# Retention in chunks of 256 tokens, output projection by halves, and panels to the ring slot whose last use comes first

### What is the reference?

```python
def _retention_block(q, k, v, state, log_g):
    L = q.shape[1]
    idx = jnp.arange(L, dtype=jnp.float32)
    diff = idx[:, None] - idx[None, :]
    decay = jnp.where(diff >= 0.0, jnp.exp(log_g[:, None, None] * jnp.maximum(diff, 0.0)), 0.0)
    scores = jnp.einsum("bqhd,bkhd->bhqk", q, k) * decay[None]
    inner = jnp.einsum("bhqk,bkhe->bqhe", scores, v)
    q_dec = jnp.exp(log_g[None, :] * (idx[:, None] + 1.0))
    cross = jnp.einsum("bqhd,bhde->bqhe", q, state) * q_dec[None, :, :, None]
    k_dec = jnp.exp(log_g[None, :] * (L - 1.0 - idx[:, None]))
    new_state = (jnp.exp(log_g * L)[None, :, None, None] * state
                 + jnp.einsum("bkhd,bkhe->bhde", k * k_dec[None, :, :, None], v))
    return inner + cross, new_state
...
    proj = h @ w_in
    q, k, v, g, b_gate, c_gate, x_in, gate_ret, gate_conv = jnp.split(proj, SPLIT_POINTS, axis=-1)
...
    y_ret = (jax.nn.silu(g) * o) @ w_o_ret
...
    merged = jax.nn.sigmoid(gate_ret) * y_ret + jax.nn.sigmoid(gate_conv) * y_conv
    return merged @ w_out + b_out, s_new, hist_new
...
        x = _layer_norm(ALPHA * x + g_t * mix, ln1_g[l], ln1_b[l])
        h2 = x * (1.0 + sc_c) + sh_c
        ffn, fh_new = _conv_ffn(h2, ...)
        x = _layer_norm(ALPHA * x + g_c * ffn, ln2_g[l], ln2_b[l])
```

### What does the change do?

A prompt pass is cut into two retention chunks of 256 tokens. The scores of a head then cover 6 blocks of 128x128 in place of 10, and so does their product with v. R2 becomes two tasks: the first makes the chunk's state product ahead of its outputs, VectorE updates the state and ScalarE copies it to bf16, and the second task's outputs use that copy. Passes 0 and 4, which start from zero, now have products with a state in their second chunk. Projection tasks stand between the two tasks.

E becomes one task for each half of the columns, and from pass 1 to 6 all blocks of the first half come before the second half. The order of the norm tasks behind E changes with it. At the start, the norm of the sample tokens and of the prompt blocks is interleaved with the first modulation panels; GpSimd waits for the constants at MA and no longer before its first task; the loads of the sample states are issued behind the panel stores of the start, and one load of parameters moves to R1 of head 3. A new panel goes to the ring slot whose panel is used last earliest in ORDER, where it went to the slot filled longest ago.

```diff
-            self.Lr = 512
+
+            self.chunks = [(0, 256, seq), (256, 256, seq)]
+            self.Lr = 256
...
-        return rb if self.smp else [0, 4, 7, 9][rb]
+        return rb if self.smp else [0, 2, 3, 5][rb]
+
+    def chunk(self, ci):
+
+        return [rb for rb, x in enumerate(self.rb) if x[0] == ci]
+
+    def fresh(self, ci):
+
+        return self.zero and ci == 0
...
-            ("R2", P, 0), ("V", P, (2, 0)), ("V", P, (2, 1)), ("YS", before, 2), ("YS", before, 3), ("ON", P, 0), ("C", P, 2),
-            ("OT", P, 0), ("R1", P, 1), ("SG", P, (2, 0)), ("SG", P, (2, 1)), ("YR", before, (0, 4)), ("C", P, 3),
-            ("R2", P, 1), ("Q", P, 2), ("ON", P, 1), ("V", P, (3, 0)), ("V", P, (3, 1)), ("OT", P, 1), ("Q", P, 3),
-            ("SG", P, (3, 0)), ("SG", P, (3, 1)), ("R1", P, 2), ("C", P, 4), ("R2", P, 2), ("C", P, 5), ("ON", P, 2), ("C", P, 6),
-            ("OT", P, 2), ("R1", P, 3), ("R2", P, 3), ("C", P, 7)]
+            ("R2", P, (0, 0)), ("V", P, (2, 0)), ("R2", P, (0, 1)), ("V", P, (2, 1)), ("YS", before, 2), ("YS", before, 3), ("C", P, 2),
+            ("ON", P, 0), ("OT", P, 0), ("R1", P, 1), ("SG", P, (2, 0)), ("SG", P, (2, 1)), ("YR", before, (0, 4)), ("R2", P, (1, 0)),
+            ("C", P, 3), ("R2", P, (1, 1)), ("Q", P, 2), ("V", P, (3, 0)), ("ON", P, 1), ("V", P, (3, 1)), ("OT", P, 1),
+            ("R1", P, 2), ("Q", P, 3), ("R2", P, (2, 0)), ("SG", P, (3, 0)), ("R2", P, (2, 1)), ("C", P, 4), ("SG", P, (3, 1)),
+            ("ON", P, 2), ("OT", P, 2), ("R1", P, 3), ("C", P, 5), ("R2", P, (3, 0)), ("C", P, 6), ("R2", P, (3, 1)), ("C", P, 7)]
...
-    for X in (SMP, P):
-        order += [("AS", X, b) for b in range(X.nb)] + [("AR", X, 0)]
-    for X in (SMP, P):
-        for b in range(X.nb):
-            order += [("AN", X, b), ("AT", X, b)]
-    order += [("M", P, i) for i in range(8)] + [("MA", P, 0)]
+    order += [("AS", SMP, 0), ("AR", SMP, (0, 1)), ("AN", SMP, 0), ("M", P, 0), ("M", P, 1), ("AT", SMP, 0)]
+    for b in (0, 2):
+        order += [("AS", P, b), ("AS", P, b + 1), ("AR", P, (b, 2)), ("M", P, b + 2), ("AN", P, b), ("M", P, b + 3), ("AT", P, b), ("AN", P, b + 1),
+                  ("AT", P, b + 1)]
+    order += [("M", P, 6), ("M", P, 7), ("MA", P, 0)]
...
+    def retention(a, k, *fill):
+
+        out = [("R2", P, (a, 0)), (k, P, fill[0]), ("R2", P, (a, 1))] + [(k, P, b) for b in fill[1:]]
+        return out + [("ON", P, a), ("R2", SMP, (a, 0)), ("R2", SMP, (a, 1)), ("ON", SMP, a)] + [(k, SMP, b) for b in fill]
...
+        if nxt:
+
+            order += [("E", P, (b, 0)) for b in range(4)]
+            for b in range(4):
+                order += [("E", P, (b, 1)), ("ES", P, b)]
+                if b == 1:
+                    order += [("ER", P, (0, 2)), ("EN", P, 0)]
+            order += [("ER", P, (2, 2))] + fill[1] + fill[2]
+        else:
+            for b in range(4):
+                order += [("E", P, (b, 0)), ("E", P, (b, 1)), ("ES", P, b)]
+                if b == 1:
+                    order += [("ER", P, (0, 2)), ("EN", P, 0)]
+                if b == 2:
+                    order += [("ET", P, 0), ("EN", P, 1)]
+            order += [("ER", P, (2, 2)), ("EH", P, 0), ("ET", P, 1), ("EN", P, 2), ("EH", P, 1)]
+        for b in range(0 if nxt else 2, 4):
+            order += [("ET", P, b), ("EH", P, b)] + ([("EN", P, b + 1)] if b < 3 else [])
+            if b < 3:
+                order += fill[3 + b]
+        order += [("FH", P, 0)]
...
-        s = min(free, key=lambda i: (owner.get(i, -1), i))
+
+        s = min(free, key=lambda i: (LAST_TASK[owner[i]] if i in owner else -1, owner.get(i, -1), i))
...
+            for u in AT_START:
+                fill_slot(u)
             load_state(0)
             load_state(1)
-            sp.dma_start(out=ptmA[:], in_=vtm[:, 0:2, :]).then_inc(ptm_in, 16)
-            for u in AT_START:
-                fill_slot(u)
...
+                elif kind == "R1" and P.smp and a == 3:
+                    sp.dma_start(out=ptmA[:], in_=vtm[:, 0:2, :]).then_inc(ptm_in, 16)
...
-                        end = P.segs[si][0] + P.segs[si][1]
+                        end = P.chunks[si][0] + P.chunks[si][1]
...
-                    t.wait_ge(act_done, act.at("v", p, a, len(P.rb) - 1))
-                    if not P.zero:
-                        t.wait_ge(act_done, act.at("Sbf", p, a, len(P.segs) - 1))
-                    for rb, (si, ib, t0, slot) in enumerate(P.rb):
+                    a, ci = a
+                    rbs = P.chunk(ci)
+
+                    def state_products():
+                        for e in range(2):
+                            ps = open_bank("kv", p, a, ci, e)
+                            for rb in rbs:
+                                i = t.matmul(ps[:, :], lhsT=ktv(P, rb)[:, e * 128:(e + 1) * 128], rhs=vv(P, a, rb),
+                                             start=rb == rbs[0], stop=rb == rbs[-1])
+                            i.then_inc(pe_done, pe.step(("kv", p, a, ci, e)))
+
+                    t.wait_ge(act_done, act.at("v", p, a, rbs[-1]))
+                    if ci == 0:
+
+                        t.wait_ge(dve_done, dve.at("ktok", p, a, rbs[-1]))
+                        state_products()
+                    if not P.fresh(ci):
+                        t.wait_ge(act_done, act.at("Sbf", p, a, ci))
+                    for rb in rbs:
+                        ib, t0 = P.rb[rb][1:3]
                         ps = open_bank("o", p, a, rb, hold=True)
                         t.wait_ge(dve_done, dve.at("smT", p, a, rb))
                         for jb in range(ib + 1):
                             i = t.matmul(ps[:n, :], lhsT=smv(P, P.score(rb - ib + jb) + ib - jb), rhs=vv(P, a, rb - ib + jb),
-                                         start=jb == 0, stop=P.zero and jb == ib)
-                        if not P.zero:
+                                         start=jb == 0, stop=P.fresh(ci) and jb == ib)
+                        if not P.fresh(ci):
                             for e in range(2):
-                                i = t.matmul(ps[:n, :], lhsT=qkv(P, a, 0, e)[:, t0:t0 + n], rhs=Sbf[:, si if P.smp else a % 2, e, :],
+                                i = t.matmul(ps[:n, :], lhsT=qkv(P, a, 0, e)[:, t0:t0 + n], rhs=Sbv(P, ci)[:, e, :],
                                              start=False, stop=e == 1)
                         i.then_inc(pe_done, pe.step(("o", p, a, rb)))
-                    t.wait_ge(dve_done, dve.at("ktok", p, a, len(P.rb) - 1))
-                    for si in range(len(P.segs)):
-                        rbs = [rb for rb, x in enumerate(P.rb) if x[0] == si]
-                        for e in range(2):
-                            ps = open_bank("kv", p, a, si, e)
-                            for rb in rbs:
-                                i = t.matmul(ps[:, :], lhsT=ktv(P, rb)[:, e * 128:(e + 1) * 128], rhs=vv(P, a, rb),
-                                             start=rb == rbs[0], stop=rb == rbs[-1])
-                            i.then_inc(pe_done, pe.step(("kv", p, a, si, e)))
+                    if ci:
+                        t.wait_ge(dve_done, dve.at("ktok", p, a, rbs[-1]))
+                        state_products()
...
+                elif kind == "R2" and not P.smp and a[1] == 0:
+
+                    a = a[0]
+                    s.wait_ge(dve_done, dve.at("S", p, a, 0, 1))
+                    if a:
+                        s.wait_ge(pe_done, pe.at("o", p, a - 1, 3))
+                    elif p:
+                        s.wait_ge(pe_done, pe.at("o", p - 1, 3, 3))
+                    s.copy(out=Sbv(P, 1), in_=Sv(P, a, 0)).then_inc(act_done, act.step(("Sbf", p, a, 1)))
...
+                    a, ci = a
                     nrb, sl = len(P.rb), 4 if P.smp else 0
-                    if a:
+                    rbs = P.chunk(ci)
+
+                    def head_stats():
+                        for rb in rbs:
+                            v.wait_ge(pe_done, pe.at("o", p, a, rb))
+                            v.bn_stats(out=st6[:n, 1, sl + rb, 0, :], in_=bank("o", p, a, rb)[:n, :]).then_inc(dve_done, dve.step())
+
+                    if ci == 0 and a:
                         v.wait_ge(pool_done, pool.at("rsH", p, a - 1))
-                    elif p and not P.smp:
+                    elif ci == 0 and p and not P.smp:
                         v.wait_ge(pool_done, pool.at("rsH", p - 1, 3))
...
+                    if ci:
+                        head_stats()
+
+                    if not P.fresh(ci):
+                        v.wait_ge(act_done, act.at("Sbf", p, a, ci))
+                    elif p:
+                        v.wait_ge(s_out[a], 16)
+                    for e in range(2):
+                        v.wait_ge(pe_done, pe.at("kv", p, a, ci, e))
+                        S, kv = Sv(P, a, ci)[:, e, :], bank("kv", p, a, ci, e)[:, :]
+                        if P.fresh(ci):
```

(84 more changed lines are left out.)

117 lines of the change are left out of this document (47 added, 70 removed), and 5 rows, old and new, of the table heads.

### What did one profiled run look like?

One profiled execution on the slowest core, in us unless ns is written; L12 is line 12 of the kernel. 1 busy time (PEld: TensorE's weight loads), 2 busy tenths in 40 slices (PEclk: granted clock), 3 DMA queues, 4 the chain that ended last, 5 costly groups with the idle time before them and its releaser, 6 DMA issues.

```text
span 3302.1 us, 51674 instructions; the slowest of 8 cores (3287.3 to 3302.1 us)
## 1 busy us (share of the span) xinstructions
PE 3041.7 (92%) x15960; PEld 1417.3 (43%) x15960; DVE 1735.2 (53%) x3464; ACT 906.2 (27%) x1532; POOL 707.6 (21%) x1021
## 2 busy tenths in 40 slices
PE   1888979889999999999999999999999999999987
PEld 0443434334444444444444444444444444444433
DVE  2445246356554665546454665546554665546365
ACT  1223124123232223413232223412232223412131
POOL 1112244220123101510133102310133101510131
PEclk9988879999999999999999999999999999999989
DMA  8999998833544344444544354443544344443433
GB/s 178 206 215 192 204 222 208 200 109 121 179 140 154 122 152 160 149 139 141 185 153 155 120 178 148 151 138 120 179 146 155 119 160 149 153 146 129 172 109 122
DMA packets 148456, 518.40 MB, mean 157 GB/s; under 512 B 18784, under 2 KB 19296, under 8 KB 147424
## 3 DMA queue, kind: packets, MB, share of 16 engines
q1 hardware_dynamic: 131200, 453.22, 40.9%
q0 software_dynamic: 16992, 61.87, 12.5%
HBM read 502.00 MB, written 74.90 MB: 175 GB/s over the span
## 4 chain that ended last, share of the span: by engine, by line
PE 75%; DVE 10%; DMA 6%; issue 4%; ACT 2%; POOL 1%; SPq 1%; DVEq 0%; POOLq 0%; ACTq 0%
PE ps L899 18%; PE ps L912 9%; PE ps L855 8%; PE ps L794 7%; PE ps L771 6%; PE ps L878 5%; PE ps L863 5%; PE ps L785 5%; DMA yp<-xa 2%; PE ps L871 2%; DVE st L1080 2%; PE ps L821 2%; PE ps L834 2%; DMA ring<-wbf 1%; PE ps L889 1%
## 5 line engine op out<-in xcount | busy, mean ns | idle before, releaser
L899 PE MATMUL ps<-hT,ring 128*128 128x512 bf16 (+1 forms) x2912 | 596.0, 367 | 10.2 <-DVE hT L1157 4.9
L899 PEld LDWEIGHTS ps<-hT,ring 128*128 128x128 bf16 x2912 | 271.1, 98 | 333.8 <-issue 23.4
L1305 DVE SCALAR_TENSOR_TENSOR tmp<-ps,fwt,tmp 128x511 f32<-128x511 f32 x352 | 263.4, 748 | 249.1 <-POOL tmp L1502 192.8
L855 PE MATMUL ps<-hT,ring 128*128 128x512 bf16 (+1 forms) x1536 | 327.1, 371 | 0.0
L912 PE MATMUL ps<-ring,gbuf 128*128 128x512 bf16 x1320 | 291.7, 381 | 6.9 <-DVE hT L1089 4.1
L794 PE MATMUL ps<-hT,ring 128*128 128x512 bf16 (+1 forms) x1152 | 243.3, 371 | 31.7 <-DVE hT L1157 11.4
L1266 DVE TENSOR_TENSOR tmp<-tmp,ps 128x512 f32<-128x512 f32 x128 | 87.9, 686 | 310.3 <-PE ps L878 185.8
L878 PE MATMUL ps<-gbuf,ring 128*128 128x512 bf16 x960 | 225.9, 390 | 15.3 <-DMA ring<-wbf 15.3
L785 PE MATMUL ps<-ring,hT 128*128 128x512 bf16 (+1 forms) x1016 | 231.3, 382 | 3.9 <-DVE S_p L1225 2.0
L863 PE MATMUL ps<-hT,ring 128*128 128x512 bf16 (+1 forms) x1088 | 232.5, 369 | 0.0
L1058 ACT ACTIVATE tmp<-ps,fwt 128x512 f32<-128x512 f32 x176 | 136.9, 778 | 339.2 <-PE ps L899 314.6
(11 more groups left out here) (195 smaller groups left out, 3872.8 us busy)
## 6 DMA issues: line engine op xcount, KB each, us to landing
ring<-wbf SPq DMA_DIRECT2D x658, 512.0 KB, 3.9
ring<-wpan POOLq DMA_DIRECT2D x62, 512.0 KB, 13.2
wbf<-ring SPq DMA_DIRECT2D x62, 512.0 KB, 10.2
xa<-xp SPq DMA_DIRECT2D x32, 512.0 KB, 6.6
xa<-wpan POOLq DMA_DIRECT2D x32, 512.0 KB, 15.7
wbf<-xa SPq DMA_DIRECT2D x32, 512.0 KB, 11.2
yp<-xa SPq DMA_DIRECT2D x32, 512.0 KB, 7.0
ring<-wmod POOLq DMA_DIRECT2D x16, 512.0 KB, 17.2
```

What stands on the lines that cost most here:

```text
L855: i = t.matmul(ps[:, 0:T], lhsT=wk[:, kc * 256 + off:kc * 256 + off + 128], rhs=h[:, kc, 0:T], start=kc == 0, stop=kc == 7)
L899: i = t.matmul(ps[:, 0:T], lhsT=wf[:, kc * 256 + off:kc * 256 + off + 128], rhs=h[:, kc, 0:T], start=kc == 0, stop=kc == 7)
L1305: v.scalar_tensor_tensor(out=y[:, o + 2 - k:o + L], in0=fa[:, o:o + L - 2 + k], scalar=fwt[:, f, k:k + 1], in1=y[:, o + 2 - k:o + L], op0= ...
```

### How fast was the old version?

| | |
|---|---|
| three timed runs | 3299.36, 3315.47, 3518.05 us (median 3315.47) |
| profiled execution | 3303.73 us; its slowest core's span 3302.1 us |
| spans of the 8 cores | 3287.3 to 3302.1 us |
| PE, DVE, ACT, POOL busy | 3041.7 (92%), 1735.2 (53%), 906.2 (27%), 707.6 us (21%) |
| PE idle in 0 to 660 us | 660 - 506.8 = 153.2 us |
| DMA | 518.40 MB, mean 157 GB/s |

### What was expected?

The prediction took TensorE to bound the kernel outside the first pass, with DMA nearly full in much of that pass. Its terms, 33 + 15 + 20 = 68 us off some 3,306, gave 3,238 us, range 3,206 to 3,272.

### What happened to the run time?

The kernel now needs 1.3% more time.

The changed kernel is slower: 1.0134 times the time before (95% interval 1.0082 to 1.0187). The medians are 3348.95 us and 3307.41 us, over 4 runs of each. The slowest core of the profiled execution spans 3345.5 us, where it was 3302.1.

A forecast was written before the change was run, and what follows sets the result against it.

The forecast's parts named there:

- within 2%: Whole kernel: outcome class for a time within 2% of the time before, chance 0.46; faster by over 2% had 0.52.
- The other side: Whole kernel: no gain over 2%; DMA-bound first pass gives 3 us, new chain restores saved waits; about 3,272 us, chance 0.46.
- the waits for the masked scores: TensorE in the retention heads: 16.4 us of waits should mostly go; counted in 15 us with panels and projection norm.
- VectorE's 205 us in 370: Outside the first pass: VectorE busy 205.50 us of a 370 us stretch, TensorE 360.72, so TensorE bounds.
- Matmuls saved: Retention heads: scores save 14.9 us, 128 fewer products 27 to 28, 32 added state products cost about 7; net 35 us.
- the sum of 33 us behind the first pass: Passes behind the first: net matmul saving, all but 2 of the 35 us.
- Panels and the norm behind the projection: Waits on panels (15.3 us) and the norm behind the output projection: 15 us more gained, together with the masked-score waits.
- The start: First pass: ending TensorE's 55.7 us wait for the first normalised block, with some feed-forward stall, gains 20 us in all.

### Why was the prediction wrong?

The forecast was 3,238 us, faster by 2%, within 3,206 to 3,272. The kernel was slower by 1.3%. That lies within 2%, to which the forecast gave 0.46, but for another reason than the one given there, which still had a gain of 34 us.

**The main cause.** A head's second chunk needs the state of its first: state product on TensorE, update on VectorE (1.28 us), copy to bf16 on ScalarE (1.04 us), product on TensorE. TensorE waits for this chain, and the tasks moved in to cover it were taken from where they covered the head norm, so TensorE waits there too. Between the scores and the gates of a pass TensorE does 5.2 us fewer matmuls at full clock (109.0 to 103.8), but idles 12.4 us in place of 3.5 (4.8 of them before second chunks, 6.7 for the head norm) and loses 5.9 us in place of 1.8 to the lower clock behind the waits. From the first scores to the first gates a pass takes 121.9 us where it took 113.3, 60 us more over 7 passes. With the retention and the old order of tasks put back, and all else of the change kept, the median span of the cores was 3256.2 us; with the change whole it is 3340.7, and it was 3292.5 before. So this part costs 84.5 us, 2.6% (3.3% by the ratios 0.9814 and 1.0134 to the time before, of which the first rests on two runs).

**The step that failed.** The forecast's sum had no term for the new chain, and none for the head norm. The other side was told as a chain that at most puts back the waits saved, 3,272 us. But the chain is not limited by what was saved. With the two chunks' tasks side by side, nothing between them and the old order of the rest, the second chunk waited 6.7 us in the first head and 3.0 to 3.2 us in the next two, and the kernel took 1.0311 times the time before. Four heads save 5.2 us of matmuls a pass; one bare chain of 3.2 us with the lower clock behind it uses up more than the 1.3 us that a head saves.

**Right by luck: the waits for the masked scores.** The forecast said that these 16.4 us should mostly go, because the state products now run ahead. They went, but not for that reason. They stood in the last head, whose two retention tasks followed one another. In the kernel with chunks of 256 in the old order the state products run ahead too, and there TensorE waits in the same place for the scaled keys, 3.9 us a pass, 23.5 us in six passes. In the changed kernel a convolution task stands between the two and covers the wait.

**What VectorE's and ScalarE's queues add.** The forecast took VectorE's 205 us in 370 as room. What counts is what stands ahead of the state update in its queue: in head 0 it is a convolution and 3.1 us of row statistics, and the update begins 5.3 us behind the state product. With the statistics moved behind the second chunk the heads took 5.9 us less a pass, with the head norm one task earlier 6.3 us less, and with both 10.0 us less (111.9 us, under the 113.3 before and level with the 112.4 of chunks of 512 in the changed kernel). So most of the loss behind pass 0 lies in where the tasks stand. The old places do not help either, since there the chain is bare (129.6 us); with the two moves the shorter chunks about break even in the heads, and the gates behind them take 1.5 us more a pass. The kernel then took 0.9927 times the time before, and its median span of 3267.2 us is still 11.0 us over the one with retention put back. Part of that is pass 0, where the heads take 13 us longer in each kernel with chunks of 256 that has the new order, and 18 with the old (237 and 242 against 224 us). On core 1 about 10 of the 13 us are idle time of TensorE (34.8 to 45.1 us), and its waits for the head norm grew from 15.3 to 23.1 us; no run isolated the cause.

**Matmuls saved: right.** 128 products and the wider scores fewer, 32 state products more: 5.2 us less a pass at full clock, 1.8 us in the pass that starts from zero, as in the sum of 33 us behind the first pass.

**Panels and the norm behind the projection: right, too small.** The forecast had 15 us for this and the masked scores. From the gates to the feed-forward a pass takes 112.0 us where it took 115.7, 26 us in 7 passes, and no wait for a panel is left (15.3 us before). With retention put back it is 110.6 us, mostly because the wait for the last head's norm, 1.2 to 1.4 us a pass, is gone too. The new slot rule and the halves of the projection were not run apart.

**The start: right in kind, too large.** The first scores begin 11.8 us earlier (126.9 to 115.1), where 20 us were forecast for the first pass. Even with retention put back the feed-forward of pass 0 begins only 2.9 us earlier, 490.1 in place of 493.0 us. With the change whole it begins at 500.0 us. From the gates to the feed-forward 9 us go again (142.4 to 151.5). There TensorE idles ahead of the output projection, 21.6 to 24.8 us on the 8 cores of the changed kernel, where it waits for GpSimd's merge. Before it was 3.4 to 4.4 us on cores 0 to 3, which stood at a lower clock there, and 13.9 to 17.0 us on cores 4 to 7, which did not; on three of those four the wait ended with a panel's DMA. The forecast's other side had 3 us for this part, with DMA as the bound of the first pass. The gain came out like that, but no run shows that DMA is the bound.

### What carries over to other kernels?

Halving a chunk of a recurrence saves products but adds a trip over other engines for each chunk: price the trip with everything that stands ahead of it in those engines' queues, and compare it with the matmuls that stand in between. A task moved to cover one wait leaves another uncovered, so look at what it covered before. A short wait of TensorE costs more than its length when the clock falls behind it. And before two profiles are compared on one core, look whether the clock of that core was the same in both.

### What did the runs show of the hardware?

Short waits were followed by the lower clock. After one of 3.44 us the granted clock was 0.50, and it was 0.60 from 1134 to 1138 us, behind four waits of 0.18 to 0.79 us within 2.8 us, after each of which TensorE did only 4 transposes of 128 columns. In the changed kernel 5.9 us a pass went this way in the heads alone, against 12.4 us of idle time. With the head norm one task earlier the idle time fell by 3.1 us a pass, and the time lost to the clock by about as much.

In pass 0 the clock was lower with no wait at all, but on half of the cores only. These are the stretches from 360 to 400 us, before on core 1, before on core 5, and after on core 1:

```profile
360.00:400.00 40.00, 40.00 (x294) 19.65 (x293) 6.59 (x15) 5.38 (x14) 9.10 (x15) 0.81 1.02 220
```

```profile
360.00:400.00 40.00, 40.00 (x335) 20.78 (x332) 7.72 (x18) 6.57 (x16) 11.67 (x19) 1.00 0.98 217
```

```profile
360.00:400.00 40.00, 40.00 (x326) 20.64 (x325) 6.55 (x16) 7.59 (x18) 10.68 (x18) 1.00 1.04 213
```

TensorE is busy for all 40 us in each, with about the same DMA traffic. In this one execution of the kernel before, cores 0 to 3 stood at 0.81 and cores 4 to 7 at 1.00, so the lower clock is no mark of that kernel. What sets it was not found. It cost little: between the gates and the projection of pass 0 cores 0 to 3 lost 17 us to the clock and idled 4, cores 4 to 7 lost 2 to 3 and idled 14 to 17, and the stretch took 98 to 99 us on the first and 94 to 96 on the others. On all of them TensorE ends the stretch by waiting for another engine or for a panel, so a faster clock there mostly lengthens that wait. From core 1 alone (4.4 to 23.8 us) the wait seems to grow by 19 us with the change; against cores 4 to 7 it grows by some 8 us, and the stretch by 4 to 9 us (to 100 to 103 us).
